# Weights and small constants stored in the order in which the chip reads them, and the first weight loads issued before GpSimd's constants

### What does this kernel compute?

```
for i in range(2):
    h = rms_norm(x, pre_norm_w[i])
    if i == 0:   # gated DeltaNet: 8 key heads, 16 value heads of 128, chunk 64
        proj = h @ w_in                      # (1024, 6176): q,k,v | z | beta logits | decay logits
        qkv  = silu(causal_depthwise_conv(proj[:, :4096], conv_w))   # width 4
        beta = sigmoid(b);  g = -exp(A_log) * softplus(a + dt_bias)
        o    = chunked_gated_delta_rule(q, k, v, g, beta)
        y    = (rms_norm(o, norm_w) * silu(z)) @ w_out
    else:        # gated short convolution
        u, B, C, z = split(h @ w_in, 4)      # (1024, 8192)
        y = (B * causal_depthwise_conv(C * u, conv_w) * silu(z)) @ w_out   # width 3
    x = x + rms_norm(y, post_norm_w[i])
```

### What does the change do?

The host hands the weights over in another order (no arithmetic on them): `gdn_w_in` becomes 48 tiles of (128 partitions, 8 x 128), so that the 8 x 128 float32 which one partition takes from a load are one run of 4096 bytes; the 32 columns of the beta and decay logits become an array of their own with 1024 bytes for each partition; `sc_w_in` becomes 64 such tiles; the two convolution weights are stored partition by partition (512 and 192 bytes each). `gcw` and `sc_cw` are then one transfer each, in place of four and three. `dt_bias` and `A_log` are copied to the 128 partitions once, 64 bytes each, and the two DVE instructions which read them repeat them by a broadcast access pattern. The waits on these loads count fewer transfers. On POOL, `pool_consts` is split: memory fills of `onesF` and the identity stay first (`pool_first`), then come the loads of `wbg` and of the first eight `g_w`, and then the rest of the constants; `g_wz` follows as before.

```diff
-    gwin_d = dt("gdn_w_in", [D, GDN_PROJ])
-    gcw_d = dt("gdn_conv_w", [4, 4096])
+    gwin_d = dt("gdn_w_tiles", [48, 128, D])
+    gwbg_d = dt("gdn_w_bg", [128, 256])
+    gcw_d = dt("gdn_conv_w", [128, 128])
...
-    swin_d = dt("sc_w_in", [D, 8192])
-    scw_d = dt("sc_conv_w", [3, 2048])
+    swin_d = dt("sc_w_tiles", [64, 128, D])
+    scw_d = dt("sc_conv_w", [128, 48])
...
-    gsrc = gwin_d.rearrange("(kc p) n -> p kc n", p=128)
-    ssrc = swin_d.rearrange("(kc p) (ty j c) -> p kc ty j c", p=128, ty=4, c=128)
+    gsrc = gwin_d.rearrange("n p (kc c) -> n p kc c", c=128)
+    ssrc = swin_d.rearrange("n p (kc c) -> n p kc c", c=128)
...
-        dtb, eA = qf[:, 2304:2560], qf[:, 2560:2816]
+        dtb, eA = qf[:, 2304:2320], qf[:, 2320:2336]
...
-            act.wait_ge(s_cdma, 16 * 7)
+            act.wait_ge(s_cdma, 16 * 4)
...
-        def pool_consts(pool):
+        def pool_first(pool):
             pool.memset(onesF[:], 1.0)
             pool_done(pool.memset(ident[:], 1.0))
             pool.wait_ge(s_pool, pool_n[0])
             pool_sel(pool, ident[:], ident[:], [[-1, 128]], ALU.is_equal, 0.0, 0, 1).then_inc(s_const, 1)
+
+        def pool_consts(pool):
             pool_sel(pool, Tri[:], onesF[:], [[1, 128]], ALU.is_ge, 0.0, 0, -1)
...
-            c = col(q, r)
-            pool.dma_start(out=gw[:, r], in_=gsrc[:, :, c:c + 128]).then_inc(s_gw[r], 16)
+            pool.dma_start(out=gw[:, r], in_=gsrc[col(q, r) // 128]).then_inc(s_gw[r], 16)
...
-                pool.dma_start(out=wz[:, h], in_=gsrc[:, :, c:c + 128]).then_inc(s_wz, 16)
+                pool.dma_start(out=wz[:, h], in_=gsrc[32 + 4 * q + h]).then_inc(s_wz, 16)
...
-            pool.dma_start(out=sw[n % NSW][:], in_=ssrc[:, :, ty, j, :]).then_inc(c_w[n % NSW], 16)
+            pool.dma_start(out=sw[n % NSW][:], in_=ssrc[16 * ty + j]).then_inc(c_w[n % NSW], 16)
...
-            pool_consts(pool)
-            pool.dma_start(out=wbg[:], in_=gsrc[:, :, 6144:6176]).then_inc(s_wbg, 16)
+            pool_first(pool)
+            pool.dma_start(out=wbg[:], in_=gwbg_d.rearrange("p (kc c) -> p kc c", c=32)).then_inc(s_wbg, 16)
             for r in range(8):
                 pool_weights(pool, 0, r)
+            pool_consts(pool)
             pool_wz(pool, 0)
...
-                    for k in range(4):
-                        sp.dma_start(out=gcw[:, k, :], in_=gcw_d[k].rearrange("(j p) -> p j", p=128), allow_slow_non_contiguous=True).then_inc(s_cdma, 16)
-                    sp.dma_start(out=dtb, in_=bass.AP(gdtb_d.tensor, 0, [[0, 128], [0, 16], [1, 16]])).then_inc(s_cdma, 16)
-                    sp.dma_start(out=eA, in_=bass.AP(galog_d.tensor, 0, [[0, 128], [0, 16], [1, 16]])).then_inc(s_cdma, 16)
+                    sp.dma_start(out=gcw[:].rearrange("p k j -> p (k j)"), in_=gcw_d).then_inc(s_cdma, 16)
+                    sp.dma_start(out=dtb, in_=gdtb_d[0].partition_broadcast(128)).then_inc(s_cdma, 16)
+                    sp.dma_start(out=eA, in_=galog_d[0].partition_broadcast(128)).then_inc(s_cdma, 16)
...
-            for k in range(3):
-                sp.dma_start(out=scw[:, k, :], in_=scw_d[k].rearrange("(j p) -> p j", p=128), allow_slow_non_contiguous=True).then_inc(scw_in, 16)
+            sp.dma_start(out=scw[:].rearrange("p k j -> p (k j)"), in_=scw_d).then_inc(scw_in, 16)
```

### What does the profiler show before the change?

The page is one execution under the profiler, slowest core; times in us unless marked ns, Lnnn a source line. Parts: engine busy times, 40 slices in busy tenths (PEclk is TensorE's granted clock), DMA queues, the critical chain, the costliest instruction groups (busy, mean ns, idle before and its releaser), DMA issues.

```text
span 2206.4 us, 36700 instructions; the slowest of 8 cores (2175.4 to 2206.4 us)
## 1 busy us (share of the span) xinstructions
PE 1632.3 (74%) x13012; PEld 932.3 (42%) x13012; DVE 1306.4 (59%) x1483; ACT 898.4 (41%) x1329; POOL 752.2 (34%) x726
## 2 busy tenths in 40 slices
PE   0047767767777677676776776676699999999998
PEld 0023544444444444444544444442344444444443
DVE  1056887777877877878777776512453444434433
ACT  1155545545556455464554554442241111111121
POOL 7003244433534434445334344340003444443200
PEclk9998999989989898999998997677899999999999
DMA  4530004000213002022002002429632455455043
GB/s 58 90 79 1 1 7 48 6 11 6 25 19 36 11 6 25 11 25 26 10 6 30 6 6 35 96 59 191 166 124 20 39 58 58 39 58 58 3 161 124
DMA packets 186081, 101.34 MB, mean 46 GB/s; under 512 B 146480, under 2 KB 171056, under 8 KB 185904
## 3 DMA queue, kind: packets, MB, share of 16 engines
q0 software_dynamic: 121744, 37.82, 17.3%
q1 hardware_dynamic: 64160, 61.18, 9.7%
HBM read 111.63 MB, written 25.17 MB: 62 GB/s over the span
## 4 chain that ended last, share of the span: by engine, by line
PE 48%; DVE 15%; issue 14%; ACT 13%; another core or an unknown queue 4%; SPq 3%; DMA 1%; POOL 1%; DVEq 0%; ACTq 0%; POOLq 0%
PE psum L556 20%; PE psum L530 8%; DVE g_t L866 7%; PE psum L284 5%; PE psum L404 3%; DVE g_Q L937 2%; PE psum L334 2%; SPq L1334 2%; DVE g_qkv L879 2%; PE psum L325 2%; ACT L650 1%; PE psum L337 1%; PE psum L443 1%; ACT g_VU L692 1%
## 5 line engine op out<-in xcount | busy, mean ns | idle before, releaser
L556 PE MATMUL psum<-hT,sc_w 128*128 128x512 bf16 x2048 | 445.4, 381 | 3.5 <-ACT hT L764 3.3
L866 DVE SCALAR_TENSOR_TENSOR g_t<-g_craw,gcw,g_t 128x512 f32<-128x512 f32 x384 | 371.3, 968 | 21.6 <-POOL g_t L1152 12.6
L556 PEld LDWEIGHTS psum<-hT,sc_w 128*128 128x128 bf16 x2048 | 200.6, 98 | 247.5 <-issue 8.8
L1152 POOL TENSOR_SCALAR g_t<-g_craw,gcw 128x512 f32<-128x512 f32 x128 | 100.8, 787 | 598.0 <-ACT g_craw L633 597.9
L284 PE MATMUL psum<-hT,g_w 128*128 128x512 bf16 x1024 | 284.1, 427 | 7.7 <-ACT g_craw L633 7.7
L949 DVE TENSOR_TENSOR g_VU<-g_VU,psum 128x1024 bf16<-128x1024 bf16 x160 | 195.3, 1220 | 152.5 <-PE psum L337 151.5
L530 PE MATMUL psum<-wo,yT 128*128 128x512 bf16 x1024 | 235.9, 394 | 21.9 <-DVE o_tmp L1021 21.9
L334 PE MATMUL psum<-g_VU,g_Q 128*128 128x64 bf16 x1536 | 83.5, 201 | 146.3 <-DVE g_Q L937 145.3
L783 ACT COPY o_tmp<-psum 128x512 f32<-128x512 f32 x64 | 37.5, 587 | 372.0 <-PE psum L556 372.0
L530 PEld LDWEIGHTS psum<-wo,yT 128*128 128x128 bf16 x1024 | 102.5, 101 | 149.5 <-issue 54.8
L325 PE MATMUL psum<-g_VU,g_AT 128*128 128x64 bf16 x1536 | 81.2, 198 | 113.1 <-DVE g_VU L949 90.2
(11 more groups left out here) (165 smaller groups left out, 2933.9 us busy)
## 6 DMA issues: line engine op xcount, KB each, us to landing
sc_w<-sc_w_in POOLq DMA_DIRECT2D x64, 256.0 KB, 8.3
xstream<-x SPq DMA_DIRECT2D x16, 512.0 KB, 7.9
g_w<-gdn_w_in POOLq DMA_DIRECT2D x32, 256.0 KB, 8.8
y_scratch<-g_y SPq DMA_DIRECT2D x32, 256.0 KB, 2.4
yT<-y_scratch SPq DMA_DIRECT2D x4, 2048.0 KB, 25.2
xt<-x SPq DMA_DIRECT2D x16, 512.0 KB, 4.3
x_scratch<-xt SPq DMA_DIRECT2D x16, 512.0 KB, 5.0
xt<-x_scratch SPq DMA_DIRECT2D x16, 512.0 KB, 3.4
```

The source lines that it names most:

```text
L556: i = pe.matmul(bank(SCB[m % 2][ty]), lhsT=sw[(4 * j + ty) % NSW][:, kc, :], rhs=hT[:, kc, nb * 512:(nb + 1) * 512], start=(kc == 0), stop ...
L866: i = dve.scalar_tensor_tensor(out=t1[:, e, :], in0=craw[:, e, kk:kk + 512], scalar=gcw[:, kk, j:j + 1], in1=t1[:, e, :], op0=ALU.mult, op ...
L1152: pool.tensor_scalar(out=t1[:, n % 4, :], in0=craw[:, n % 4, 0:512], scalar1=gcw[:, 0, j:j + 1], scalar2=0.0, op0=ALU.mult, op1=ALU.add).t ...
```

### How long did it take before?

| what | value |
|---|---|
| time, median of three runs | 2202.92 us (2200.14 to 2203.6) |
| profiled execution, its time | 2207.9 us |
| span of its slowest core (core 5) | 2206.4 us |
| spans of the eight cores | 2175.4 to 2206.4 us |
| PE busy | 1632.3 us (74%) |
| DVE busy | 1306.4 us (59%) |
| ACT busy | 898.4 us (41%) |
| POOL busy | 752.2 us (34%) |
| DMA packets | 186081, of which 146480 under 512 bytes |

### Did it help?

Run time went down by 3.4%.

The changed kernel takes 0.9656 of the time before (95% interval 0.9626 to 0.9685), 3.4% less. Three executions gave 2126.22, 2123.86 and 2123.35 us; two more, of 2277.08 and 2266.21 us, had one die at a lower clock and are left out. Predicted were 2118 us, 3.9% less, in a range of 2100 to 2142.

A forecast was written before the change was run, and what follows sets the result against it. Bounds: small constants on SP's queue delaying x's fifth tile, and waits in mixer 0 out. 2207.9 - 71 (head) - 14 (mixer 0 out) = 2123 us, the median 5 us below: 2118 us, range 2100 to 2142.

The forecast's parts named there:

- the second term: Mixer 0 out: 14 us gained on DVE's wait for a residual tile, between 0 and 23.
- the number of pieces that cost, not their bytes: Head, SP's queue: 20480 small pieces of constants hold up x's fifth tile; 384 pieces replace them.
- Rival 3: Head: reads of one address, not their number, hold the queue; half of the 71 us stays, 2153 us; chance 0.05.
- The earliest end: Head: L256 can't start before 56.5 us, from ACT free at 20.5 plus 36.0 for the tiles from the fifth on.
- The weights' price: Head: eight early `g_w` loads take 17 us of the DMA engines, half of it, 8 us, delaying L256.
- rival 1: Head: the weights crowd x out, 26 us all ahead; L256 at 90 us, time 2141 us; chance 0.15.
- POOL's contention: Head: POOL's constants now run beside the normalisation and slow `nhn`; 2 us, between nothing and 11.
- `sc_cw` as one transfer frees SP of nearly all of the 37.2 us: Mixer 0 out: SP's time between 1511.34 and 1548.55 goes, so the residual tile comes at 1548, 11 us earlier.
- rival 2: Mixer 0 out gives nothing: twelve `sc_w` pass ahead, `w_pre` up to 25 us later; 2132 us; chance 0.12.
- core 5's 14.5 us behind the head: After the head: core 5, clock 0.925, needs 14.5 us more than core 3 with 0.935.
- Rival 4: Whole kernel slower: denser PE work lowers the granted clock; with 0.860 it is 2212 us; chance 0.02.
- my 3.3 against 2.1 us: Weight loads: DMA time for each load, 3.3 us in the old layout, 2.1 in runs of 4096 bytes.

The follow-up runs named there:

- constants only: The kernel before with only `gcw`, `sc_cw`, `dt_bias` and `A_log` loaded as after, weights and POOL's order as before: 0.9607 of the time before.
- `sc_cw` by elements: The changed kernel with the three element-wise loads of `sc_cw` again: 0.9658 of the time before.
- `sc_w` late: The changed kernel with POOL issuing the twelve `sc_w` loads only after eight output tiles of mixer 0: 0.9542 of the time before.

### Why was the prediction right, and where it was not?

**The sum.** Predicted were -71 and -14 on core 5; its stages show -68.0 and -17.4. The size came out, in part by other mechanisms than those given: for the second term that is luck, as shown below. Of the prediction's own signs of being wrong one was there, a longer wait for `w_pre`.

**Where the head's wait came from.** It was SP's small constants, as predicted, and their removal alone moves L256 to 62 us. The step that failed is its reason, "the number of pieces that cost, not their bytes". Of 66.9 us, 46.2 belong to 4096 of the 20480 pieces, and they cost 2.0 when each has its own address. For `gcw` (20.7 us), which has no shared address, the number or the 4 bytes of a piece is left, and no run parts these two. Rival 3 had the mechanism (the reads "all hit one address") and not the price: with 16 times fewer, `A_log` lands in 17.3 us (core 1) and no half of the wait stays. Its counter-argument, that `gcw` held SP by itself for 19.65 us, was good evidence for a part, not against the rest.

**The terms of the head.** The earliest end, 56.5, wasn't reached by any kernel: without weights ahead it is 62 to 66. The weights' price was taken as 8 us; undoing the order gave 6.8, with the place of POOL's constants in it; rival 1's 26 did not come. (Rival 1's sum also names 11 us for POOL and adds 8; with 11 it is 2145, 3 above the top of the range.) POOL's contention, set at 2, may be too small: one `nhn` takes 4.35 us, beyond the 3.12 on which it was based, but the constants-first order has that overlap as well, so no run parts it from the rest. L256 came 3.4 us later than the forecast on core 5, within what was given (56 to 75 us).

**Mixer 0 out: right in size, wrong in mechanism.** The step "`sc_cw` as one transfer frees SP of nearly all of the 37.2 us", and with it the 14 us taken for the second wait, failed: "constants only" has the second wait at 16.9 to 22.6, and "`sc_cw` by elements" gives back 1.0 us of the stage. The store of the first tile stands behind the `yT` pieces in SP's queue, and the issue of these took 24.84 us beside the weight loads; on core 5 the store is issued at 1461.80, where the prediction had 1512 less the head's gain, 1444:

```profile
1430.52 24.84 SPq L1297 DMA_DIRECT2D yT<-y_scratch  x2
...
1455.40 6.29 SPq L1333 DMA_DIRECT2D sc_cw<-sc_conv_w  x1
...
1461.80 0.66 SPq L1336 DMA_DIRECT2D x_scratch<-xt  x1
```

What the change did is rival 2's mechanism: the twelve `sc_w` pass ahead (57.3 to 19.3 us), `w_pre` comes later (20.0 to 30.2), PE's first wait grows by 13.8 us, past the +10 that was its upper end, and the second wait is over before it begins. Rival 2 took the two for equal; on core 5 the first grew by 13.8 us and 24.5 of the second went. Undoing `sc_w`'s layout alone brings both back and costs 6.7 us of the stage.

The other part of core 5's 17.4 us is its clock before. PE and the granted clock (PEclk) at L530, in windows of the stage before:

```profile
core 5: us, PE busy (x) PEld busy (x), PEclk, DMA share, GB/s
...
1510.00:1520.00 10.00, 9.65 (x38) 3.90 (x37) 0.81 1.17 190
1520.00:1530.00 10.00, 9.65 (x38) 3.90 (x37) 0.81 1.19 214
```

and after, with the wait ahead of it:

```profile
core 5: us, PE busy (x) PEld busy (x), PEclk, DMA share, GB/s
...
1430.00:1440.00 10.00, 0.00 (x0) 0.00 (x0) 0.50 1.05 227
...
1455.00:1460.00 5.00, 4.72 (x23) 2.01 (x21) 1.00 0.97 304
```

In the idle time the granted clock is 0.50, its level of 1.2 GHz. After the change it is 1.00, the level of 2.4 GHz, from 1455 on, PE having come back at 1448.03; before, this core had a mean of 0.81 all the way between its two waits. L530's matmuls take 115.3 us of PE in the stage instead of 125.2, 10 of the 17.4 us. Six cores (0 to 3, 6, 7) had 114.5 to 117.2 us before and 113.6 to 115.7 after, and gain almost by the waits alone, 8.6 in the mean, of which 1.3 are PE's. In the 15 executions beside the experiments in which the kernel before took 2189.83 to 2219.28 us, cores 4 and 5 had a granted clock of 0.929 to 0.935. So these 10 us look like those of the one execution that was profiled, and without them the second term is some 7 us and not 14; why cores 4 and 5 had the lower clock there stays open. The prediction also read core 5's 14.5 us behind the head as lasting: 12.5 of them lie in this stage (172.4 against 159.9 on core 3), and after the change the two cores need 2050.1 and 2048.0. Rival 4, a lower clock overall, is out: 0.930 to 0.935 on all cores.

**What the layout of the weights was worth.** The Trainium skill (DMA: Bandwidth & Descriptors, Specifications) gives full line rate from 512 bytes on, which would leave the weights as they were. The rows settle neither this nor my 3.3 against 2.1 us: with that layout alone undone the median landing time of the 64 `sc_w` is 6.0 to 11.6 us over the eight cores, and after the change 5.7 to 7.7.

What the longer runs changed is the share: beside a full SP queue twelve of them landed in 19.3 us instead of 52.2 with the old layout, at `w_pre`'s expense. POOL's queue in this stage (packets, MB, share of 16 engines), on core 5 with the old layout ("constants only") and after:

```profile
q0 software_dynamic: 12480, 3.15, 22.3%
```
```profile
q0 software_dynamic: 1728, 3.15, 11.7%
```

The same bytes go in a seventh of the packets. By the Trainium skill (DMA: Bandwidth & Descriptors, Queues, rings and completion order) an engine changes queues a packet at a time. The trace agrees with the rule as the prediction used it; that the length of a packet is what sets the share is argued from these counts, not shown by a run of its own.

**At nothing.** The steady loops stayed as they were, and L260 on core 5 waits for DVE, not for POOL's constants, as predicted.

### What carries over to other kernels?

A small constant that is copied by reading one DRAM address thousands of times can hold up a stream behind it for tens of microseconds; read it once per partition and broadcast it on chip, and look for single-element loads too. Before making a prefetch faster, see whose transfer ends the wait beside it: here a queue of longer pieces took the engines from the queue that was needed first, and a prefetch that is held back until it is needed (0.9542, `sc_w` late) can beat one that starts at once (0.9656). When two waits in one stage share their traffic, the end of one is no gain until the other has been looked at: compare the stage's length, not the wait.

### What did the runs show of the hardware?

- 2048 reads of 64 bytes from one address, behind 2048 from another, landed in 77.1 us; from addresses of their own in 24.0; 512 from one address, behind 512, in 31.5.
- 16384 elements of 4 bytes held SP's issue for 32.88 us, where 128 runs took 1.42, and L256's start came 20.7 later.
- The same bytes in runs of 4096 instead of 512 bytes landed in 19.3 instead of 52.2 us beside a full queue; over all 64 loads the medians of the cores overlap (5.7 to 7.7 against 6.0 to 11.6).
- An `nhn` of DVE took 4.35 us beside a large POOL operation of 4.85, and 1.28 at the shortest.
